# Output stores moved from GpSimd's queue to SyncE's, later norms, and one more cast use for each weight block

## The edit

- The blocks' last cast use goes from use k % 4 to use 1 + k % 4 (counted from 0); the store of the bf16 copy goes with it. That makes 280 casts instead of 200, 360 loads of the copy instead of 440, and 80 stores as before. No copy is stored in the first use.
- y is stored by SyncE's queue, in the stream of loads: at projection block 4 it stores row groups 0 and 1 of the finished tile, each followed by the load of x over it; at block 6 it stores groups 2 and 3; at block 8 it loads x over them. The last tile but one is stored during the last a2, the last one at the end. GpSimd stores nothing any more.
- In the projections the four norms of the next tile, and their four transposes on TensorE, each stand one step later in the program order of ScalarE, VectorE and TensorE.
- The gains 2 and 3, the bands and the pool map are loaded later, after the first a1.

```diff
--- before.py
+++ after.py
@@ -233,7 +233,7 @@
 
 
         use_no = [blk_no[:n].count(k) for n, k in enumerate(blk_no)]
-        stored_at = {k: min(k % 4, NT - 1) for k in range(NSTREAM)}
+        stored_at = {k: min(1 + k % 4, NT - 1) for k in range(NSTREAM)}
         store_n = {k: n for n, k in enumerate(blk_no) if use_no[n] == stored_at[k]}
         cast_list = [n for n, k in enumerate(blk_no) if use_no[n] <= stored_at[k]]
         cast_set = set(cast_list)
@@ -409,13 +409,13 @@
                         kv_product(ti, 2)
                     if c == 1:
                         kv_product(ti, 3)
-                    if nxt and c >= 1:
-                        tr(n1_idx(ti + 1), c - 1, 0)
+                    if nxt and c >= 2:
+                        tr(n1_idx(ti + 1), c - 2, 0)
                 for c in range(NTT):
                     e.wait_ge(s_ev, ti * 16 + 9 + c)
                     project(ti, 16 + c, 4, c)
-                    if nxt and c == 0:
-                        tr(n1_idx(ti + 1), 3, 0)
+                    if nxt and c < 2:
+                        tr(n1_idx(ti + 1), 2 + c, 0)
 
 
             def scores(ti, c):
@@ -729,33 +729,35 @@
                 take_q(ti, 0)
                 take_q(ti, 1)
                 take_q(ti, 2)
-                if nxt:
-                    norm1(ti + 1, 0)
                 take_qkT(ti, 0)
                 take_q(ti, 3)
                 if nxt:
-                    norm1(ti + 1, 1)
+                    norm1(ti + 1, 0)
                 take_v(ti, 0)
                 take_qkT(ti, 1)
+                if nxt:
+                    norm1(ti + 1, 1)
                 take_v(ti, 1)
+                take_v(ti, 2)
+                take_qkT(ti, 2)
                 if nxt:
                     norm1(ti + 1, 2)
-                take_v(ti, 2)
-                take_qkT(ti, 2)
                 take_v(ti, 3)
                 if nxt:
                     norm1(ti + 1, 3)
                 take_g(ti, 0)
                 take_qkT(ti, 3)
                 take_g(ti, 1)
+                take_g(ti, 2)
                 if nxt:
                     evict_T(xnT, n1_idx(ti + 1), 0, 0)
-                take_g(ti, 2)
                 take_g(ti, 3)
+                take_u(ti, 0)
                 if nxt:
                     evict_T(xnT, n1_idx(ti + 1), 2, 0)
-                for c in range(NTT):
-                    take_u(ti, c)
+                take_u(ti, 1)
+                take_u(ti, 2)
+                take_u(ti, 3)
 
             def take_bands(ti, g):
                 e.wait_ge(s_p1, ti * 4 + g + 1)
@@ -833,10 +835,6 @@
                     e.dma_start(out=gc_t[:], in_=c_gc).then_inc(c_sem, 16)
                     e.dma_start(out=pscale_t[:], in_=pscale).then_inc(c_sem, 16)
                     e.dma_start(out=retg_b[:], in_=retg.partition_broadcast(128)).then_inc(c_sem, 16)
-                if f == 10:
-                    e.dma_start(out=gain_t[2][:], in_=gains[2].partition_broadcast(128)).then_inc(g_sem[2], 16)
-                if f == 16:
-                    e.dma_start(out=gain_t[3][:], in_=gains[3].partition_broadcast(128)).then_inc(g_sem[3], 16)
             e.wait_ge(c_sem, 80)
             norm_mix(0, 0)
             norm_mix(0, 1)
@@ -849,6 +847,9 @@
                 for f in range(NF):
                     silu(i + 1, 0, f)
                     retention_piece(i, f)
+                    if i == 0 and f in (14, 16):
+                        g = f // 2 - 5
+                        e.dma_start(out=gain_t[g][:], in_=gains[g].partition_broadcast(128)).then_inc(g_sem[g], 16)
                 for tt in range(NTT):
                     norm2(i, tt)
                 evict_T(xnT, n2_idx(i), 0, 0)
@@ -990,18 +991,18 @@
                 if ti == 0:
                     evict_T(xmT, nm_idx(0), 3, 0)
                 rope_k(ti, 2)
+                rope_k(ti, 3)
                 if nxt:
                     norm1(ti + 1, 0)
-                rope_k(ti, 3)
+                state(ti, 0)
                 if nxt:
                     norm1(ti + 1, 1)
-                state(ti, 0)
+                state(ti, 1)
                 if nxt:
                     norm1(ti + 1, 2)
-                state(ti, 1)
+                state(ti, 2)
                 if nxt:
                     norm1(ti + 1, 3)
-                state(ti, 2)
                 state(ti, 3)
                 if nxt:
                     evict_T(xnT, n1_idx(ti + 1), 1, 0)
@@ -1083,8 +1084,7 @@
                 r = e.tensor_scalar(out=retg_b[:, hh * 128:(hh + 1) * 128], in0=retg_b[:, hh * 128:(hh + 1) * 128],
                                     scalar1=fac_t[:, hh:hh + 1], scalar2=None, op0=ALU.mult)
             r.then_inc(s_rg, 1)
-            for i in range(1, 4):
-                e.wait_ge(g_sem[i], 16)
+            e.wait_ge(g_sem[1], 16)
             for tt in range(NTT):
                 add_down(0, 0, 0, tt)
             add_down(0, 0, 1, 0)
@@ -1101,6 +1101,9 @@
                 for f in range(NF):
                     act(i + 1, 0, f)
                     retention_piece(i, f)
+                if i == 0:
+                    e.wait_ge(g_sem[2], 16)
+                    e.wait_ge(g_sem[3], 16)
                 wout_and_norm2(i)
                 down_with_norm2_T(i + 1, 0, n2_idx(i))
                 add_down(i + 1, 0, 1, 0)
@@ -1196,24 +1199,19 @@
                     e.wait_ge(s_btok, 4 * (n - 3))
                 e.tensor_tensor(out=sgb[:, c, :], in0=sg32[:], in1=retg_b[:], op=ALU.mult).then_inc(s_sgb, 1)
 
-            def store_y(ti):
-                for tt in range(NTT):
-                    r0 = ti * T + tt * 128
-                    e.wait_ge(s_y, ti * 4 + tt + 1)
-                    e.dma_start(out=y[r0:r0 + 128, :], in_=hbuf[ti % 2][:, tt, :]).then_inc(o_sem[ti % 2][tt], 16)
-
             e.dma_start(out=ident[:], in_=c_ident).then_inc(id_sem, 16)
             cast_upto(4)
             e.wait_ge(g_sem[0], 16)
             for tt in range(NTT):
                 e.wait_ge(x_sem[0][tt], 16)
             cast_upto(NS)
-            e.dma_start(out=bands[:], in_=c_bands).then_inc(pw_sem, 16)
-            e.dma_start(out=poolw_t[:], in_=pool_w.rearrange("g c e -> c g e")).then_inc(pw_sem, 16)
             e.memset(R32[:], 0.0).then_inc(s_rinit, 1)
             e.memset(Rbf[:, 0, :], 0.0).then_inc(s_rinit, 1)
             for i in range(NT):
                 cast_upto(place[("in", i, 0)] + NS)
+                if i == 0:
+                    e.dma_start(out=bands[:], in_=c_bands).then_inc(pw_sem, 16)
+                    e.dma_start(out=poolw_t[:], in_=pool_w.rearrange("g c e -> c g e")).then_inc(pw_sem, 16)
                 for c in range(NTT):
                     rope_q(i, c)
                     if c == 2:
@@ -1223,15 +1221,7 @@
                     e.wait_ge(s_rg, 1)
                 for c in range(NTT):
                     gate(i, c)
-                if i < last - 1:
-                    cast_upto(place[("b2", i, NG - 1)] + NS + 1)
-                    store_y(i)
             cast_upto(len(stream))
-            store_y(last - 1)
-            store_y(last)
-            for b in range(2):
-                for tt in range(NTT):
-                    e.wait_ge(o_sem[b][tt], 16 * ((NT + 1 - b) // 2))
 
         def sync_program(e):
             def load_x(ti, tt):
@@ -1239,6 +1229,11 @@
                     e.wait_ge(o_sem[ti % 2][tt], 16 * (ti // 2))
                 r0 = ti * T + tt * 128
                 e.dma_start(out=hbuf[ti % 2][:, tt, :], in_=x[r0:r0 + 128, :]).then_inc(x_sem[ti % 2][tt], 16)
+
+            def store_y(ti, tt):
+                r0 = ti * T + tt * 128
+                e.wait_ge(s_y, ti * 4 + tt + 1)
+                e.dma_start(out=y[r0:r0 + 128, :], in_=hbuf[ti % 2][:, tt, :]).then_inc(o_sem[ti % 2][tt], 16)
 
             def load_rope(ti):
                 if ti >= 2:
@@ -1268,18 +1263,27 @@
                         load_x(1, tt)
                 if (st, k) == ("b1", 0) and ti >= 1:
                     load_rope(ti)
+                if (st, ti, k) == ("a2", last, NS + 2):
+                    for tt in range(NTT):
+                        store_y(last - 1, tt)
                 if st == "in" and 1 <= ti < last:
                     if k == 4:
+                        store_y(ti - 1, 0)
                         load_x(ti + 1, 0)
+                        store_y(ti - 1, 1)
                         load_x(ti + 1, 1)
                     if k == 6:
+                        store_y(ti - 1, 2)
+                        store_y(ti - 1, 3)
+                    if k == 8:
                         load_x(ti + 1, 2)
-                    if k == 8:
                         load_x(ti + 1, 3)
             for n in range(len(stream) - LAG, len(stream)):
                 if is_stored(n):
                     e.wait_ge(cast_sem[n % NS], 16 * n_cast[n])
                     e.dma_start(out=scr[blk_no[n]], in_=ring[n % NS][:]).then_inc(wb_sem[n % NS], 16)
+            for tt in range(NTT):
+                store_y(last, tt)
```

## The program it belongs to

```python
h = x
h = h + 0.5 * swiglu(rmsnorm(h, ffn1_norm), ffn1_w1, ffn1_w3, ffn1_w2)   # 1024 -> 2816 -> 1024
u = rmsnorm(h, mix_norm)
u_pool, q, k, v, g = jnp.split(u @ w_in, [512, 1024, 1536, 2048], axis=-1)
a = pool_mixer(u_pool, pool_w, pool_scale)       # trailing means, minus the token, then a small map
b = retention(q, k, v, g, ret_norm)              # rope on q and k, chunks of 128, recurrent state
h = h + jnp.concatenate([a, b], axis=-1) @ w_out
h = h + 0.5 * swiglu(rmsnorm(h, ffn2_norm), ffn2_w1, ffn2_w3, ffn2_w2)
return rmsnorm(h, final_norm)

def rmsnorm(x, gain):
    return x * lax.rsqrt(jnp.mean(x * x, axis=-1, keepdims=True) + EPS) * gain
def swiglu(x, w1, w3, w2):
    return (jax.nn.silu(x @ w1) * (x @ w3)) @ w2
```

## Where the time went without the edit

| what | value |
|---|---|
| time, median of 3 | 2480.76 us (2479.13 to 2482.82) |
| the profiled execution's own time | 2479.43 us |
| span of its slowest core (core 3) | 2477.9 us (cores 2455.3 to 2477.9) |
| TensorE matmul busy | 2354.8 us, 95% |
| VectorE, ScalarE, GpSimd busy | 33%, 32%, 13% |
| chain that ended last | PE 84%, DMA 8%, DVE 3% |
| mean DMA share, 0 to 100 us and 100 to 200 us | 0.99, 0.95 |
| mean DMA share, 300:400, 400:500, 500:600, 600:700, 700:800 us | 0.84, 0.94, 0.82, 0.73, 0.84 |
| matmul busy, 0 to 100 us and 100 to 200 us | 73.0 and 78.8 us |
| start of a1 on PE, tiles 1 to 7, us | 221.8, 541.2, 848.8, 1149.6, 1446.0, 1741.9, 2037.9 |

### Its profile

How to read it: one execution, slowest core, us unless ns; L and a number is a source line. 1 busy time by engine, 2 the same in 40 slices (tenths; PEclk the granted TensorE clock), 3 DMA queues, 4 the chain that set the end, 5 groups by cost and what they waited for, 6 DMA issues and landing times.

```text
span 2477.9 us, 36168 instructions; the slowest of 8 cores (2455.3 to 2477.9 us)
## 1 busy us (share of the span) xinstructions
PE 2354.8 (95%) x12188; PEld 1115.6 (45%) x12188; DVE 814.1 (33%) x1301; ACT 794.7 (32%) x1521; POOL 319.1 (13%) x433
## 2 busy tenths in 40 slices
PE   6779999979999799998999999999999999999997
PEld 3335444434444444444444444444444444444443
DVE  2125232332323423234232443216232162342322
ACT  2116331144221542116331362214522145235211
POOL 2114111220011300012000310004000040030000
PEclk9989999989999899999999999999999999999999
DMA  9989979888597875956448544445435364344361
GB/s 189 188 179 188 184 130 188 164 240 178 124 211 156 252 188 132 230 144 227 149 143 218 193 161 149 148 133 213 144 116 182 133 221 139 121 156 142 127 213 69
DMA packets 119408, 418.75 MB, mean 169 GB/s; under 512 B 13760, under 2 KB 17984, under 8 KB 119232
## 3 DMA queue, kind: packets, MB, share of 16 engines
q1 hardware_dynamic: 83712, 291.54, 34.8%
q0 software_dynamic: 34224, 122.21, 28.6%
q10 hardware_dynamic: 1296, 2.69, 0.4%
HBM read 463.08 MB, written 58.72 MB: 211 GB/s over the span
## 4 chain that ended last, share of the span: by engine, by line
PE 84%; DMA 8%; DVE 3%; issue 3%; ACT 1%; POOL 0%; DVEq 0%; SPq 0%; ACTq 0%; POOLq 0%
PE ps L313 46%; PE ps L324 24%; PE ps L336 5%; PE ps L543 4%; DMA ring<-wf 4%; DMA y<-h 2%; PE ps L295 2%; DMA h<-x 2%; DVE krot L969 1%; ACT v_tok L703 0%; DVE R L979 0%; DMA scr<-ring 0%; ACT xnb L649 0%; PE ps L448 0%; DVE kcos L966 0%
## 5 line engine op out<-in xcount | busy, mean ns | idle before, releaser
L313 PE MATMUL ps<-xnT,ring 128*128 128x512 bf16 x5632 | 1245.0, 380 | 9.6 <-DMA ring<-wf 8.5
L313 PEld LDWEIGHTS ps<-xnT,ring 128*128 128x128 bf16 x5632 | 548.0, 98 | 654.7 <-issue 17.9
L324 PE MATMUL ps<-ring,actT 128*128 128x512 bf16 x2816 | 624.4, 382 | 14.5 <-DMA ring<-wf 14.5
L933 DVE TENSOR_TENSOR actT<-silu,ps 128x512 bf16<-128x512 f32 x352 | 241.9, 687 | 1000.4 <-PE ps L313 876.6
L324 PEld LDWEIGHTS ps<-ring,actT 128*128 128x128 bf16 x2816 | 275.7, 98 | 345.6 <-issue 27.2
L689 ACT ACTIVATE silu<-ps 128x512 f32<-128x512 f32 x352 | 210.7, 599 | 687.8 <-PE ps L313 678.6
L336 PE MATMUL ps<-ring,xmT 128*128 128x512 bf16 x1280 | 296.8, 385 | 6.9 <-DMA ring<-scr 6.7
L1167 POOL DMA_DIRECT2D ring<-wf x200 | 106.5, 538 | 1082.3 <-PE ps L313 618.8
L939 DVE SCALAR_TENSOR_TENSOR h<-ps,h 128x512 f32<-128x512 f32 x128 | 88.5, 691 | 458.5 <-PE ps L324 458.5
L649 ACT ACTIVATE xnb<-h 128x1024 bf16<-128x1024 f32 x96 | 102.1, 1064 | 339.9 <-DVE h L939 107.9
L336 PEld LDWEIGHTS ps<-ring,xmT 128*128 128x128 bf16 x1280 | 123.2, 99 | 142.9 <-issue 13.4
(11 more groups left out here) (73 smaller groups left out, 1180.9 us busy)
## 6 DMA issues: line engine op xcount, KB each, us to landing
ring<-scr SPq DMA_DIRECT2D x440, 512.0 KB, 4.5
ring<-wf POOLq DMA_DIRECT2D x200, 512.0 KB, 13.2
scr<-ring SPq DMA_DIRECT2D x80, 512.0 KB, 9.4
h<-x SPq DMA_DIRECT2D x32, 512.0 KB, 9.5
y<-h POOLq DMA_DIRECT2D x32, 512.0 KB, 8.3
gain<-gains ACTq DMA_DIRECT2D x4, 512.0 KB, 9.6
rope<-c_rope SPq DMA_DIRECT2D x8, 256.0 KB, 5.0
bands<-c_bands POOLq DMA_DIRECT2D x1, 384.0 KB, 34.7
```

What stands on the lines that cost most here:

```text
L313: r = e.matmul(out=psum[2 * (f % 2) + half][:], lhsT=w[:, half, kc, :], rhs=xnT[:, kc, :], start=(kc == 0), stop=(kc == KC - 1))
L324: r = e.matmul(out=psum[4 + tt][:], lhsT=actT[:, f, tt * 128:(tt + 1) * 128], rhs=w[:, m % 4, :], start=(f == 0), stop=(f == NF - 1))
L933: e.tensor_tensor(out=actT[:, f, :], in0=silu_t[f % 2][:], in1=psum[2 * (f % 2) + 1][:], op=ALU.mult).then_inc(s_act, 1)
```

## Forecast, written ahead of the run

It took TensorE to bound the kernel, busy 2354.8 of 2477.9 us, and summed 2480.8 - 14 - 10 - 9 = 2448 us. It predicted 2450 us, 8 times in 10 between 2430 and 2472.

## On the chip

Faster: a run takes 0.94% less time than it did.

The changed kernel took 2461.0 us, median of 5, against 2480.76 us before. The ratio is 0.9906, with a 95% interval of 0.9883 to 0.9928. The profiled execution took 2461.0 us.

A forecast was written before the change was run, and what follows sets the result against it.

The forecast's parts named there:

- The start: First 200 us, DMA engines nearly full: about 11 copy stores dropped and two gains deferred, 14 us gained.
- x of the next tile: Projections before tiles 2 to 4: SyncE's stores of y and later norms outweigh added casts, 10 us gained in the end.
- The half that gains: Tiles 2, 3, 4 start a1 23, 12, 5 us late; SyncE's y stores and later norms return about half.
- The term for the casts: Tile 1 casts all 80 blocks, about 296 us of DMA; next tiles each swap 20 loads for casts, 35 us.
- The price of a cast: DMA time of one weight-block cast, derived from the transfers of q1: 3.3 us.
- The steady projections: TensorE's waits for qrot and state shrink through earlier GpSimd rope and one norm fewer: 1.5 us in six tiles, 9 us.
- the other side: Tiles 1 to 3: DMA falls behind, TensorE awaits casts at each a2, some 15 us a tile, 2492 us; slower 0.07.

## Review

### Why the prediction was right in its direction and wrong in one of its terms

**The main cause.** The kernel is faster because three of its four parts gain, and it would be faster still without the fourth. Storing y by SyncE's queue alone took 2463.8 us (ratio 0.9932), the later norms alone 2468.5 us (0.9947) and the later loads of constants alone 2474.3 us (0.9945, against a kernel before that took 2482.8 to 2490.1 us beside it); the three together, with the cast rule put back, 2440.5 us (ratio 0.9839). The added cast use alone took 2493.2 us (ratio 1.0052). In the whole change it costs the step from ratio 0.9839 to 0.9906, 21.7 us of mean span: 2449.6 instead of 2427.9 us.

**The start: mechanism right, size slightly low.** The prediction said that the 16 DMA engines bound the first 200 us, and that about 11 dropped copy stores and two deferred gains give 14 us. The mean start fell by 17.3 us, from 220.4 to 203.1 us. The added casts alone, and with them the dropped stores, gave 7.8 us and not the larger part; the later loads alone gave 6.4 us, where the prediction had counted 3 us for two gains and nothing for the bands and the pool map. Those two stood in front of casts in GpSimd's queue at 25 us, and in the kernel before a1 stopped for casts for 4.27 and 4.24 us; with these loads and the two gains moved and nothing else it did not stop. The later norms alone gave 1.8 us and y alone 0.8 us.

**x of the next tile: the step that failed.** The prediction said that y from SyncE's queue and norms that ask later return about half of the lateness of x in tiles 1 to 3 (some 20 of 40 us), that the added casts take some of it back, and "I count 10 us gained in the end". Measured from the start of a1 of one tile to that of the next, in the mean of the 8 cores, tiles 1 to 3 together became 14.2 us longer. The half that gains was there and smaller: without the added casts those three tiles are 12.6 us shorter than before (906.2 against 918.8 us). The term for the casts, some 10 us, was mis-sized: they cost 26.8 us in these tiles (933.0 against 906.2 us). Of that 25.7 us lie in the three projection stages, 8.4, 8.4 and 8.9 us, where y must go out and x come in beside the casts. In tile 1, on the slowest cores, the two first stores of y took 10.05 and 16.47 us with the added casts and 6.65 and 6.02 us without them. What sets the time of the second store is how many casts GpSimd has issued just ahead of it: over 24 landings in three kernels it took 5.9 to 6.8 us behind none, 9.4 and 11.2 us behind one, 13.1 to 17.3 us behind two to five, and the next transfer of the chain waits for its landing. Another 5.5 us are a2 and b2 of tile 1, where TensorE waits three times for a cast; in a2 and b2 of tile 0, which drop their stores, 4.4 us come back.

The price of a cast was not what failed. The prediction put it at 3.3 us of all 16 engines, and in the changed kernel the queue that carries the 280 casts, and beside them only three small constants, took 38.6% of 2459.4 us, 3.4 us each. Two of its readings were slightly off, and neither moves its sum: the plain transfers before were 560 and not 564 (440 loads, 80 copy stores, 32 loads of x and 8 of rope), and GpSimd's queue shows four casts, not five, issued just ahead of the late store of y. The prediction's own numbers held the warning, 296 us of DMA in a tile of about 296 us. It then charged the load only as an amount that fits or doesn't, and not as slower transfers for everyone who shares the engines.

The order of the transfers was a rival cause. With all four stores of y issued ahead of the loads, and the same casts, the kernel took 2457.2 us (ratio 0.9885), and the projections of tiles 1 to 3 became only 2.0 to 3.4 us shorter. The Trainium skill, page "DMA: Bandwidth & Descriptors", section "Issuing engines are not separate DMA queues", says that transfers started by different engines run on the same 16 DMA engines and interleave. The runs agree: moving y to another queue did not keep it clear of the casts, it took 16.47 us beside them.

**The steady projections: mechanism right, the sum met by luck.** The prediction said 1.5 us in each of six tiles, 9 us, since GpSimd's rope no longer stands behind the stores of y and VectorE has one norm fewer ahead of each state. Tiles 4, 5 and 6 became 3.3, 2.9 and 2.9 us shorter, 9.1 us together: twice the size in half the tiles, since tiles 1 to 3 wait for x. Of it 1 us a tile is y's and 2 us are the norms'. Either alone took the wait for qrot from 2.28 to about 1.8 us (1.76 and 1.80), both together to 0.78 us; the norms alone took the wait for the state from 1.80 to 0.86 us.

**The end: missed.** The prediction had no term for it, and it gave 6.0 us. Before, GpSimd issued the last store of y at 2469.40 us and the span ended at 2477.9 us, 8.5 us later; after, SyncE issues it at 2456.5 us and the span ends at 2459.4 us, 2.9 us later. First the last two stores of the kernel before and GpSimd's DRAIN at the end of its program (line, engine, operation, count, ns, start us), then the stores of y of the changed kernel with their times from issue to landing, and the same DRAIN:

```profile
2467.45 0.53 POOL L1203 DMA_DIRECT2D y<-h  x1 [4.21 <-DVE h L919]
...
2469.40 0.53 POOL L1203 DMA_DIRECT2D y<-h  x1 [1.42 <-DVE h L919]
```

```profile
L1289 POOLq DRAIN  x1: 5287/5287/5287, 2472.4 to 2472.4; - x1
```

```profile
L1236 SPq DMA_DIRECT2D y<-h x32: 332/378/984, 447.6 to 2456.5; - x32
...
DMA to landing us min/median/max: 2.7/8.6/19.1
```

```profile
L1293 POOLq DRAIN  x1: 5628/5628/5628, 2210.5 to 2210.5; - x1
```

The last store lands in 2.7 to 2.9 us in both. Before, GpSimd waits for that landing, and only then runs a DRAIN of 5.29 us; the last events of the other engines come behind it, and it ends 0.2 us before the span does. After, GpSimd stores nothing and waits for no store, so its DRAIN of 5.63 us runs at 2210.5 us, long before the end. With y by SyncE alone the end is 6.1 us shorter, so that move gives all of it. Most of the rest is the issue of the last store, by GpSimd 0.5 us after VectorE's last result, by SyncE 0.1 us after it.

**The sum.** Predicted were 14 + 10 + 9 = 33 us, measured as mean spans 17.3 - 14.2 + 9.1 + 6.0 = 18.2 us. That the time still came out inside the range is in part luck: of the 24.2 us missed in tiles 1 to 3, 3.3 us at the start and 6.0 us at the end came back, the latter from something that no term held. The time named as the other side, 15 us lost a tile through waits for casts in a2, had the right culprit and mostly the wrong place: a2 and b2 lost 5.5 us once, the projections over 8 us three times.

### What to carry to other kernels

When work is moved between stretches of a kernel whose DMA engines are nearly full, sum the DMA time of each stretch, and look also at what is issued just ahead of each small transfer on the critical path: here a store of 0.5 MB took 6 us with no cast just ahead of it and 13 to 17 us behind two to five, while the share of the stage rose only from 0.87 to 0.91. A change of four parts that gains may hold one that loses, and only runs of single parts show which. Where an engine's last work is a wait for a store, look at what that engine does behind it: here the same store by another engine ended the program 5.6 us sooner. In a start that is bound by DMA, count all the constants that are loaded there and ask of each when it is first read.

### What the runs showed of the hardware that had not been expected

The end of the program after the last store of y took 8.5 us when GpSimd had issued that store and 2.9 us when SyncE had, with 2.9 and 2.7 us to landing. The difference is GpSimd's last DRAIN: 5.29 us in the kernel before, 2.84 us with the later loads alone, 2.51 us with the added casts alone, 5.6 to 9.1 us where GpSimd stores nothing and it runs off the path at 2170 to 2210 us. Why its length differs no run shows.

A store of 0.5 MB on SyncE's queue took 5.9 to 6.8 us in 14 of 24 cases, with no cast issued by GpSimd in the 10 us ahead of it, and 13.1 to 17.3 us in the 8 cases behind two to five casts: transfers on another queue delay it, and those issued just behind it hardly do.

Neighbouring cores do not finish together. Spans and granted clocks of the kernel before, the first two cores:

```profile
core 0: 2475.7 us, clock 0.983
core 1: 2456.4 us, clock 0.988
```

In the 8 profiled executions of all kernels one core of each pair (0 and 1, 2 and 3, 4 and 5, 6 and 7) was longer, by 7.6 to 22.4 us in 31 of the 32 pairs and by 0.1 us in one, and which core it was changed from run to run. In this execution core 0 began a1 of tile 1 at 221.3 us and core 1 at 217.8, of tile 2 at 540.4 and 525.3, of tile 3 at 846.5 and 828.4, of tile 5 at 1443.8 and 1424.2; from tile 5 on both ran at 296 us a tile. So most of the difference comes while casts load the DMA engines. The Trainium skill, page "HBM Reference", section "Specifications (TRN2)", says that the two cores of a domain share its bandwidth. The pairs in the traces fit that; no run here put a core alone on its memory, so the cause of the difference was only argued.
